# A hybrid RWKV-7 and chunk-attention block on eight cores: tail weights loaded in the last iterations, part of the tail's work set between the last state steps

### Which function is being tuned?

```python
h = rms_norm(x, g_pre_mix)
p_rwkv, q, k, v, z_ga, z_gb = split(h @ w_in)
# RWKV-7: S_t = S_{t-1} diag(w_t) - (S_{t-1} kk_t)(kk_t a_t)^T + v_t k_t^T,  y_t = S_t r_t
y = group_norm(y, per head of 64) * lnx_w + lnx_b
y_a = (y + bonus * v) * (sigmoid(zg) @ gate_up)
y_b = chunk_attention(q, k, v, rel_bias)
mixed = sigmoid(z_ga) * (y_a @ w_branch_a) + sigmoid(z_gb) * (y_b @ w_branch_b)
x = x + rms_norm(mixed @ w_out, g_post_mix)
k_mem, v_mem = split(rms_norm(mem, g_mem) @ w_kv)          # 256 memory tokens, 4 heads of 128
x = x + rms_norm(cross_attention(rms_norm(x, g_pre_cross) @ w_q, k_mem, v_mem) @ w_o, g_post_cross)
x = x + rms_norm((silu(h @ w_gate) * (h @ w_up)) @ w_ffn_out, g_post_ffn)   # hidden width 2816
```

### What was edited?

The two activation buffers `act_hi` and `act_lo` are no longer read after the last `av` product of pair 7. From then on the ring of the tail (now 8 slots) lies over `act_hi`, and over `act_lo` lie eight `wb` units and, once these are used, the four places for the high and the low parts of split units. The gate units use the ring's slots. The weights' split buffers take the transposed memory (`memT`).

- Iteration 8 loses mk, mv and mV. `wb` moves there from iteration 9, as two halves wbl and wbr of eight matmuls. l1 and l2 become plain products with `h_own`, like r. The gate product `gt` becomes its last step (slot 17). SP loads all `wb` units ahead of gate unit 10, then the tail's first units.
- Iteration 9 has as fillers the memory values (mv0 to mv7, six matmuls each, two a unit) and, for six of eight units, the first branch (`wa0` to `wa5`). ScalarE and VectorE split 14 tail units there. The group norm of pairs 0 to 6 (896 columns) runs beside them: sums and the reciprocal on VectorE, square and root on ScalarE, and seven element-wise operations on POOL. The result is transposed as yT0 (after mv7) and yT1 (after wa1).
- The tail starts with half of the memory keys (`mka`), the group norm of the last 128 columns, the last tile's transpose and the two last `wa` units (`wz`). The other memory keys stand after `wz` (`mkb`) and after `wo` (`mkc`). `mka` is 2 units of 24 matmuls, `mkb` and `mkc` are one each.

```diff
@@ tables of the order of work
-BLOCK_ORDER += [(f"{name}{h}", PAIRS) for name in ("mk", "mv") for h in range(MH)]
-PE_STATE_LAST = {**{n: [f"seq{n + 1}"] for n in range(12)}, 12: ["seq13", "seq14"], 13: ["yv"]}
+PE_STATE_LAST = {**{n: [f"seq{n + 1}"] for n in range(13)}, 13: ["seq14", "yv"]}
-PE_MEMORY = {8: ["mT0", "mT1"], 10: ["mk0", "mk1"], 11: ["mk2", "mk3"], 12: ["mv0", "mv1"], 14: ["mv2", "mv3"], 15: ["mV0"], 16: ["mV1"], 17: ["l1", "l2"]}
+PE_MEMORY = {8: ["mT0", "mT1"], 9: ["l1"], 11: ["l2"], 17: ["gt"]}
-PE_LAST = {n: [f"wb{n}"] for n in range(14)}
-PE_LAST.update({13: ["wb13", "wb14", "wb15"]})
+PE_GATES.update({9 + n: [f"wbl{2 * n}", f"wbl{2 * n + 1}"] for n in range(4)})
+PE_GATES.update({13: ["wbr0", "wbr1"], 14: ["wbr2", "wbr3"], 15: ["wbr4", "wbr5"], 16: ["wbr6", "wbr7"]})
+PE_LAST = {n: [f"mv{n}"] for n in range(8)}
+PE_LAST.update({7: ["mv7", "yT0"], 8: ["wa0"], 9: ["wa1", "yT1"], 10: ["wa2"], 11: ["wa3"], 12: ["wa4"], 13: ["wa5"]})
+PARTS = {"k": 8, "v": 8, "ak": 4, "av": 4, "ga": 8, "gb": 8, "wbl": 8, "wbr": 8, "mv": 8, "wa": 6}
+UNCOUNTED = ("wa", "mv")
+GATE_UNITS, B_UNITS = 16, 8
...
+UNITS = [("mv", 4), ("wa", 6), ("mka", 2), ("wz", 2), ("mkb", 1), ("wo", 8), ("mkc", 1), ("cq", 4), ("co", 4)]
+UNITS += [(f"f{n}{s}", 4) for n in range(FFN // FN) for s in "gu"] + [("fd", FFT)]
+RING, SPLIT_RING = 8, 4
+MIX_SPLITS = [[0, 1], [2], [3]] + [[]] * 12
+for slot, used in {3: 0, 5: 1, 6: 2, 8: 3, 9: 4, 10: 5, 11: 6, 12: 7, 13: 8, 14: 9}.items():
+    MIX_SPLITS[slot] = SPLITS_AFTER.get(used, [])
+MIX_SPLIT_COUNT = max(k for ks in MIX_SPLITS for k in ks) + 1
+MIX_LOADED = RING + SPLIT_UNITS[MIX_SPLIT_COUNT - 1] + 1
...
+def high_of_unit(e, act, k):
+    u = SPLIT_UNITS[k]
+    act.wait_ge(e.u_in[u % RING], 16 * (u // RING + 1))
+    if k >= SPLIT_RING:
+        act.wait_ge(e.u_done, SPLIT_UNITS[k - SPLIT_RING] + 1)
+    e.nc.scalar.activation(e.u_whi[:, k % SPLIT_RING, 0:width_of(u)], e.ring[:, u % RING, 0:width_of(u)], ACT.Copy).then_inc(e.u_high, 1)
+def low_of_unit(e, vec, k):
+    u = SPLIT_UNITS[k]
+    part = slice(0, width_of(u))
+    vec.wait_ge(e.u_high, k + 1)
+    e.nc.vector.tensor_tensor(e.u_wlo[:, k % SPLIT_RING, part], e.ring[:, u % RING, part], e.u_whi[:, k % SPLIT_RING, part].bitcast(F32), ALU.subtract).then_inc(e.u_low, 1)
...
@@ steps_at
+    if i > PAIRS and slot < 14:
+        return state[:1] + filler + state[1:]
@@ hybrid_block
+        e.hi, e.lo = (e.placed(n, [P, KT, SEQ], wide + k * KT * SEQ * 4, F32R) for k, n in enumerate(("act_hi", "act_lo")))
+        e.ring = e.placed("ring", [P, RING, SEQ], wide)
+        e.b_ring = e.placed("b_ring", [P, B_UNITS, SEQ], wide + RING * SEQ * 4)
+        e.u_whi, e.u_wlo = (e.placed(n, [P, SPLIT_RING, SEQ], wide + (RING + k * SPLIT_RING) * SEQ * 4, F32R) for k, n in enumerate(("unit_hi", "unit_lo")))
+        e.w_hi, e.w_lo = (e.placed(n, [P, SPLITS, KT, P], split + k * SPLITS * KT * P * 4, F32R) for k, n in enumerate(("w_hi", "w_lo")))
+        e.memT = [e.placed(n, [P, KT, MEM], split + k * KT * MEM * 4, F32R) for k, n in enumerate(("memory_hi", "memory_lo"))]
+        e.hid = e.placed("ffn_hidden", [P, FFN], split)
+        e.z = e.placed("row", [P, 6, SEQ], rows)
+        e.yhi, e.ylo = (e.placed(n, [P, KT, P], rows + k * SEQ * 4, F32R) for k, n in ((1, "y_hi"), (2, "y_lo")))
+        e.lnw, e.gate, e.bonus_v = e.z[:, 0], e.z[:, 3], e.z[:, 5]
@@ mix_phase: tables of ScalarE and VectorE
-VEC_MEMORY = {3: ["mean"], 4: ["factor"], 8: ["mT0", "mT1"], 17: ["l1", "l2"]}
+VEC_MEMORY = {3: ["mean"], 4: ["factor"], 8: ["mT0", "mT1"], 9: ["l1"], 11: ["l2"], 14: ["wbl"], 17: ["y sum", "y mean"]}
+VEC_LAST = {0: ["wbr"], 1: ["y var", "y ms"], 2: ["y rs"], 8: ["yT0"], 9: ["yT1"]}
+ACT_LAST = {0: ["gt", "y square"], 1: ["y root"], 8: ["mv", "yT0"], 9: ["yT1"]}
+Y_STEPS = ["sum", "mean", "center", "square", "var", "ms", "rs", "scale", "gain", "add", "gated"]
+ACT_MEMORY = {0: ["load"], 2: ["squares"], 3: ["root_of_mean"], 4: ["ga"], 5: ["scaled"], 8: ["gb", "mT0", "mT1"], 9: ["l1"], 11: ["l2"]}
@@ SP of mix_phase
+                product_done(sp, ("aq", "r")[u], PAIRS - 1)
+            elif u == RAWS:
+                product_done(sp, "av", PAIRS - 1)
+            elif u >= RAWS + RING:
+                gate_unit_used(sp, u - RING)
...
-            if BLOCK_ORDER[b] == ("mk0", PAIRS):
-                for u in range(GATE_UNITS):
+            if BLOCK_ORDER[b] == ("l1", PAIRS):
+                for u in range(RAWS + RING):
                     load_gate_unit(u)
-                for u in range(GATE_UNITS - GATE_RING, GATE_UNITS - GATE_RING + RAWS):
+                for n in range(B_UNITS):
+                    sp.dma_start(e.b_ring[:, n], d["mix_units"][GATE_UNITS + 2 * (n % 4) + n // 4]).then_inc(b_in, 16)
+                for u in range(RAWS + RING, GATE_UNITS):
+                    load_gate_unit(u)
+                for u in range(RAWS):
                     gate_unit_used(sp, u)
...
+        product_done(sp, "TV", PAIRS)
+        sp.dma_start(gup[0][:], d["gate_up2"][:, 0]).then_inc(gup_in, 16)
+        product_done(sp, "mT1", PAIRS)
+        taken_out(sp, "sc", PAIRS)
+        sp.dma_start(gup[1], d["gate_up2"][:, 1]).then_inc(gup_in, 16)
+        for u in range(RING):
+            gate_unit_used(sp, u + 10 if u + 10 < GATE_UNITS else u + RAWS)
+            load_unit(e, sp, u)
+        product_done(sp, "mT1", PAIRS)
+        sp.dma_start(lnb[:], bass.AP(tensor=d["g_rows"].tensor, offset=ROW_LNB * D, ap=[[0, P], [1, D]])).then_inc(rows_in, 16)
+        product_done(sp, "F", PAIRS)
+        product_done(sp, "ownF", PAIRS)
+        sp.dma_start(e.lnw, bass.AP(tensor=d["g_rows"].tensor, offset=ROW_LNW * D, ap=[[0, P], [1, D]])).then_inc(ln_in, 16)
+        for u in range(RING, MIX_LOADED):
+            load_unit(e, sp, u)
@@ POOL of mix_phase
+        y_done("mean")
+        tt(y_heads(y_wide), y_heads(y_wide), each(e.gst[:, 0, 0:of_y], N), ALU.add).then_inc(e.y, 1)
+        taken_out(pool, "bon", PAIRS)
+        filled_with(pool, "H", PAIRS)
+        tt(y_heads(e.bonus_v), y_heads(e.v_own[:]), each(e.bonus[:], N), ALU.mult).then_inc(e.bonus_made, 1)
+        pool.wait_ge(rows_in, 16)
+        pool.wait_ge(e.bonus_made, 1)
+        tt(e.bonus_v, e.bonus_v, lnb[:], ALU.add).then_inc(e.bonus_made, 1)
+        y_done("rs")
+        tt(y_heads(y_wide), y_heads(y_wide), each(e.gst[:, 3, 0:of_y], N), ALU.mult).then_inc(e.y, 1)
+        pool.wait_ge(ln_in, 16)
+        y_done("scale")
+        tt(y_wide, y_wide, e.lnw[:, 0:(PAIRS - 1) * P], ALU.mult).then_inc(e.y, 1)
+        pool.wait_ge(e.bonus_made, 2)
+        y_done("gain")
+        tt(y_wide, y_wide, e.bonus_v[:, 0:(PAIRS - 1) * P], ALU.add).then_inc(e.y, 1)
+        taken_out(pool, "gt", PAIRS)
+        y_done("add")
+        tt(y_wide, y_wide, e.gate[:, 0:(PAIRS - 1) * P], ALU.mult).then_inc(e.y, 1)
@@ TensorE of mix_phase
+            if product == "wa":
+                u = FIRST["wa"] + int(name[2:])
+                taken_out(pe, "gt", PAIRS)
+                taken_out(pe, "yT0" if u < FIRST["wa"] + 4 else "yT1", i)
+                k = (u - FIRST["wa"]) // 2
+                split_product(e, pe, u, e.ps[(u - FIRST["wa"]) % 2], lambda kt: (e.yhi[:, kt], e.ylo[:, kt]), HALF, (2 * k, 2 * k + 1), 0, KT - 1).then_inc(e.u_done, 1)
+                return
+            if product == "mv":
+                n, t = int(name[2:]) // 2, int(name[2:]) % 2
+                if name == "mv0":
+                    taken_out(pe, "H", PAIRS)
+                last = split_product(e, pe, FIRST["mv"] + n, e.ps[4 + t], lambda kt: tuple(w[:, kt, t * P:(t + 1) * P] for w in e.memT), HALF, (2 * n, 2 * n + 1), 0, KT - 1)
+                if t:
+                    last.then_inc(e.u_done, 1)
+                return
@@ ScalarE and VectorE of mix_phase, in the last iteration
+                if i > PAIRS:
+                    if slot == 0:
+                        product_done(act, "wbr", PAIRS)
+                    for k in MIX_SPLITS[slot] if slot < len(MIX_SPLITS) else ():
+                        high_of_unit(e, act, k)
+                    for name in ACT_LAST.get(slot, ()):
+                        memory(name, i)
+                if i > PAIRS:
+                    for k in MIX_SPLITS[slot] if slot < len(MIX_SPLITS) else ():
+                        low_of_unit(e, vec, k)
+                    for name in VEC_LAST.get(slot, ()):
+                        memory(name, i)
@@ TensorE of tail_phase
+            memory_keys("mka", 0)
+            pe.wait_ge(y_gated, 1)
+            tr(e.ps[7][:, 0:P], y7, e.ident).then_inc(yT_mm, 1)
+            pe.wait_ge(yT_lo, 1)
+            for n in range(2):
+                unit(FIRST["wz"] + n, n, place(0), HALF, (KT - 2, KT - 1), 0, KT - 1)
+            memory_keys("mkb", 4)
             transposed(mixed, merged, 0, mT_mm, 2)
             gemm("wo", 2, place(0), KT, mT_lo)
+            memory_keys("mkc", 6)
...
@@ ScalarE of tail_phase
```

(16 more changed lines are left out.)

476 lines of the change are left out of this document (249 added, 227 removed).

### Where does the old version spend its time?

The page is one execution under the profiler, slowest core; times in us unless marked ns, Lnnn a source line. Parts: engine busy times, 40 slices in busy tenths (PEclk is TensorE's granted clock), DMA queues, the critical chain, the costliest instruction groups (busy, mean ns, idle before and its releaser), DMA issues. The chain is left out here.

```text
span 950.7 us, 20192 instructions; the slowest of 8 cores (937.0 to 950.7 us)
## 1 busy us (share of the span) xinstructions
PE 850.7 (89%) x8590; PEld 676.9 (71%) x8590; DVE 590.1 (62%) x1122; ACT 454.0 (48%) x669; POOL 134.3 (14%) x58
## 2 busy tenths in 40 slices
PE   1799999999999999999999999989894666699986
PEld 2578788688688678679679679448741544399975
DVE  2516686785785786686686686456114773278875
ACT  5435563464463463453553562444302454267764
POOL 0222213113113112112112111006302000000000
PEclk9899999999999999999999999999995777778888
DMA  8322313202203203202202203744707980479992
GB/s 246 117 72 85 105 40 94 87 26 93 88 26 93 88 26 92 90 26 91 91 26 81 73 24 102 222 133 123 233 1 230 326 271 0 122 220 326 322 332 85
DMA packets 37801, 117.05 MB, mean 123 GB/s; under 512 B 4016, under 2 KB 5056, under 8 KB 37584
## 3 DMA queue, kind: packets, MB, share of 16 engines
q1 hardware_dynamic: 31360, 101.07, 33.2%
q10 hardware_dynamic: 6352, 14.69, 5.1%
HBM read 115.17 MB, written 5.82 MB: 127 GB/s over the span
## 5 line engine op out<-in xcount | busy, mean ns | idle before, releaser
L593 PE MATMUL banks<-act_hi,w_hi 128*128 128x512 f32 (+2 forms) x608 | 228.3, 376 | 10.5 <-PEq L232 6.8
L595 PE MATMUL banks<-act_hi,w_lo 128*128 128x512 f32 (+2 forms) x608 | 209.8, 345 | 1.4 <-issue 1.4
L594 PE MATMUL banks<-act_lo,w_hi 128*128 128x512 f32 (+2 forms) x608 | 209.4, 344 | 0.0
L552 POOL TENSOR_TENSOR w_lo<-w_raw,w_hi 128x1024 fp32r<-128x1024 f32 x41 | 98.4, 2402 | 503.6 <-ACT w_hi L838 503.6
L593 PEld LDWEIGHTS banks<-act_hi,w_hi 128*128 128x128 f32 x608 | 115.3, 190 | 41.2 <-issue 18.4
L1587 DVE TENSOR_TENSOR tail_w_low<-tail_w_ring,tail_w_high 128x704 fp32r<-128x704 f32 (+1 forms) x106 | 108.0, 1023 | 34.9 <-ACT tail_w_high L1486 33.6
L595 PEld LDWEIGHTS banks<-act_hi,w_lo 128*128 128x128 f32 x608 | 115.3, 190 | 13.5 <-issue 1.6
L594 PEld LDWEIGHTS banks<-act_lo,w_hi 128*128 128x128 f32 x608 | 115.8, 191 | 9.7 <-issue 1.9
L1486 ACT ACTIVATE tail_w_high<-tail_w_ring 128x704 fp32r<-128x704 f32 (+1 forms) x106 | 95.3, 899 | 55.4 <-PE banks L1385 46.4
L1172 DVE TENSOR_TENSOR lane_products<-a_lanes,inverse_lanes 128x126 f32<-128x126 f32 (+22 forms) x248 | 79.2, 319 | 5.4
L1075 DVE SCALAR_TENSOR_TENSOR state<-banks,chunk_decay,chunk_add 128x64 f32<-128x64 f32 x112 | 31.8, 283 | 76.2 <-PE banks L612 76.2
(11 more groups left out here) (282 smaller groups left out, 1464.6 us busy)
## 6 DMA issues: line engine op xcount, KB each, us to landing
w_raw<-in_wblocks SPq DMA_DIRECT2D x59, 512.0 KB, 4.2
tail_w_ring<-in_units SPq DMA_DIRECT2D x46, 512.0 KB, 9.0
tail_w_ring<-in_ffn_units SPq DMA_DIRECT2D x64, 352.0 KB, 6.0
bias_scratch<-ext_scratch SPq DMA_DIRECT2D x8, 640.0 KB
bias<-bias_scratch ACTq DMA_DIRECT2D x8, 640.0 KB, 4.8
x_tok<-in_x_win SPq DMA_DIRECT2D x8, 512.0 KB, 12.2
w_raw<-in_mix_units SPq DMA_DIRECT2D x8, 512.0 KB, 5.4
tail_gain_rows<-in_g_rows ACTq DMA_DIRECT2D x7, 512.0 KB, 12.4
```

The source lines that it names most:

```text
L552: tt(wlo[:, n % SPLITS], loaded(pool, *SPLIT_BLOCKS[n]), whi[:, n % SPLITS].bitcast(F32), ALU.subtract).then_inc(w_lo, 1)
L593: mm(to, whi[:, s, kt], e.hi[:, kt, cols], start=kt == 0, stop=False)
L594: mm(to, whi[:, s, kt], e.lo[:, kt, cols], start=False, stop=False)
L595: last = mm(to, wlo[:, s, kt], e.hi[:, kt, cols], start=False, stop=kt == KT - 1)
```

### How fast was the old version?

| | |
|---|---|
| median of 3 runs | 956.95 us (952.15 to 958.03) |
| the profiled execution | 952.65 us |
| its span, slowest core (3) | 950.7 us |
| spans of the 8 cores | 937.0 to 950.7 us |
| TensorE busy in the span | 850.7 us (89%) |
| VectorE, ScalarE, POOL busy | 590.1, 454.0, 134.3 us |

### Faster or slower?

The kernel now needs 1.2% less time.

The changed kernel takes 943.88 us in the median, the kernel before on the same chip 957.49 us: a ratio of 0.9884, 95% interval 0.9856 to 0.9912, so 1.2% faster. The profiled executions took 942.81 us after and 952.65 us before, 9.8 us apart. I predicted 941 us with a range of 926 to 955. In some executions cores of one die (0 to 3 or 4 to 7) run at a lower clock and end later (two of the changed kernel's six, 969 and 991 us, and one of six before, 1016 us): the medians hold them, the ratios and intervals don't, and bonus_halves, where cores 6 and 7 were so in the profiled execution, is read on core 1 of the other die.

The account below looks back on a forecast made before the run. TensorE all but saturated in iterations 1 to 7, then 44.1 us of loads and narrow VectorE work from Y to the merge. Terms -11.3 + 5.0 + 14.2 - 24.5 + 1.0 = -15.6 us gave 941 us, range 926 to 955.

Parts of the forecast that it names:

- Part 1: Iteration 8, TB to the end of H: removed work shortens 44.5 us to 33.2, saving 11.3 us.
- Part 2: Iteration 8: gate unit 10 arrives late behind the wb units, +5.0 us (3.3 wait, 1.7 clock), bounds 0 and +9.
- Part 3: Iteration 9, H to Y: waits for GpSimd's norm and blocked low parts, 44.9 us against 30.7, +14.2; bounds 38.0 and 61.
- TensorE's own walk: Step-by-step schedule of iteration 9 from H: mv0 at 6.0 us, mv7 done at 25.0, wa0 at 31.6.
- Part 4: Y to the merge: 19.6 us instead of 44.1, saving 24.5; bounds 15.5 and 24 us.
- Part 5: Behind the merge: low 18, copy of the keys, warmer wo and shorter ring, together +1.0 us, between -2 and +3.
- A: Rival, chance 0.20: gate unit in time, POOL and VectorE don't block each other, clock stays up; -30.2 us, 927 us.
- B: Rival, chance 0.13: iteration 9 runs at the lower clock, product steps 2.6 instead of 1.39 us; 956 us.
- C: Rival, chance 0.07: iteration 9's split-weight ring doesn't run ahead, 4.3 us a step; 960 to 977, middle 969 us.
- D: Rival, no chance given: hidden layer waits for weights, so moved work doesn't shorten the whole; costs 1.6 us, 943 us.
- a sign of being wrong: No pause at unit 10, 1.39 us product steps throughout with Y before 715, or ScalarE awaiting weights in the hidden layer.
- what would show it: H 6 us earlier, Y some 8 later, merge near 743; pauses at unit 10 and yT0, low parts slow beside POOL.

Follow-up runs that it names:

- bonus_halves: gate_first, pool_halves, low_first and tail_order together, three gain rows loaded later, GpSimd's bonus rows also in halves; ratio 0.9684 to the kernel before.
- gate_first: Changed kernel with SyncE issuing all sixteen gate units before the eight wb units; 934.2 us, ratio 0.981 to the kernel before.
- pool_narrow: Changed kernel with GpSimd's seven group norm operations on 128 columns only, the rest left out; median 936.1 us, ratio 0.9827 to the kernel before.
- low_first: Changed kernel with VectorE making low part 0 right behind H's copy, ahead of the group norm's first sum; ratio 0.9866 to the kernel before.
- pool_halves: Changed kernel with GpSimd's last four norm operations in two column halves, yT0 waiting for the first only; ratio 0.9833 to the kernel before.
- tail_order: Changed kernel with splits, gain row loads and merge reordered between Y and wo; median 938.1 us, ratio 0.9819 to the kernel before.
- apart: Changed kernel with iteration 9's mv, yT and wa products all behind seq14, not between state steps; median 945.5 us, ratio 0.9934 to the kernel before.

### Why the prediction held, and where it missed

The time was met, 943.9 us for 941, but part of that is luck. The sum stood for a difference of -15.6 us, and the profiled executions, from which it was worked out, differ by 9.8, the ratio is worth some 11. The 4.3 us that the forecast added for the step from the profiled execution to the median hid more than half of that: after the change the median lay 1.1 us above the profiled execution. Of the five terms three came within 1.2 us; the two others, parts 2 and 5, were 3.5 and 2.1 us too low. Point by point:

- **Part 1**, the removed work: TB to H 32.0 us for 33.2. Right.
- **Part 2**, the late gate unit: the right cause at the right unit, mis-sized. I had 3.3 us of wait and 1.7 us of clock; it was 5.51 and 2.9 (unit 10's product 3.75 for 1.88, the next 2.79 for 1.88, a seq 0.48 for 0.33): +8.5, just inside my 0 to +9. The step that missed is "at 330 GB/s this takes 30.2 us". The rate was 333 and 338 GB/s only from 616 us on; in the three windows before it was 258, 308 and 329, though the DMA share was 0.90 to 1.03. The mean of 592 to 624 us is 307 GB/s, by which the 9.96 MB take 32.4 us and, with the 1.5 us of latency that no run shows by itself, the unit is there at 625.9, where I had 623.7 and it was 626.0. gate_first shows that the pause and the clock behind it, 8.3 us, were the order of the queue.
- **Part 3**, H to Y: 45.9 for 44.9, and GpSimd's chain, counted from H, held: reciprocal 16.2 (16.8), its end 27.8 (28.4), wa0 31.6 (31.6). TensorE's own walk did not, and its marks agree by luck. mv0 came at 7.5 us for 6.0, since GpSimd's bonus began ahead of low part 0 and not behind it; the first two steps then ran at the lower clock (6.0 us for both instead of 3.7), where I had none; and the pauses at the following low parts, 1 to 3 us in half of the first eight steps, never came: between mv0 and mv7 TensorE has no wait. So mv7 was done at 24.4 (25.0). By the Trainium skill, SBUF — State Buffer, Who interferes with whom, two SBUF operands on VectorE and GpSimd's reads exclude each other; the traces agree, with 5.97 against 2.35 us for two low parts, and 1.43 against 0.47 us on the other side. Its price on the path I put at 4.5 us, and no run isolates it: GpSimd's work and the blocking together gave 4.5 us on one core and 6.1 to 7.3 on seven (pool_narrow), order alone gave 3.0 (low_first), and not waiting for columns that aren't needed 4.2 (pool_halves). A part of what the walk called blocking was order.
- **Part 4**, Y to the merge: 20.2 for 19.6, with its pieces: boundary 3.3 (3.1), memory keys 7.3 (7.5), the last tile 2.8 (2.8), `wz` 4.3 (3.8), splits ahead of the merge 2.5 (2.4). Right; tail_order shows that 8.8 of these 20 were only order.
- **Part 5**, behind the merge: +3.1 for +1.0, over the end of my bounds. Low part 18 cost 0.93 as I had it (merge to `wo` 4.53; before 3.60). The copy of the keys cost nothing: the pause of TensorE behind `wo` and mkc stayed where it was. The remaining 2.2 us are two later stretches. `wo` to the hidden layer took 67.9 us before and takes 69.1 now (820.24 - 751.17), the hidden layer to the end 119.5 and 120.6. Timelines of TensorE, first the kernel before, then after: the scores of the cross-attention, the first product of the hidden layer, and the last transposes behind it:

```profile
797.89 1.99 PE L1430 MATMUL banks<-mem_k,tail_cross_q_T 128*128 128x256 f32 x8 [0.69 <-ACT tail_cross_q_T L1540]
...
831.17 0.66 PE L1383 MATMUL banks<-tail_w_high,tail_act_high 128*128 128x352 f32 x1 [0.56 <-DVE tail_act_low L1600]
...
908.25 0.64 PE L1452 MATMUL banks<-consts,tail_ffn_hidden 128*128 128x128 f32 x3 [3.42 <-DVE tail_ffn_hidden L1706]
```

```profile
785.14 3.58 PE L1603 MATMUL banks<-mem_k,tail_cross_q_T 128*128 128x256 f32 x8 [0.69 <-ACT tail_cross_q_T L1706]
...
820.24 0.66 PE L209 MATMUL banks<-unit_hi,y_hi 128*128 128x352 f32 x1 [0.56 <-DVE y_lo L1762]
...
898.41 0.90 PE L1625 MATMUL banks<-consts,ffn_hidden 128*128 128x128 f32 x3 [4.43 <-DVE ffn_hidden L1857]
```

  The first stretch, +1.1, is for the most part clock: the scores took 3.58 us at a granted clock of 0.53 and before 1.99 at 1.00, +1.6; `cq` gives 1.1 back (8.8 us for 9.9), and `wo` and `co` add 0.4 and 0.2. The second is the last pause, 4.43 for 3.42 us. The timeline of ScalarE after, a high part of `fd`:

```profile
891.27 1.06 ACT L191 ACTIVATE unit_hi<-ring 128x1024 fp32r<-128x1024 f32 x1 [0.77 <-DMA ring<-in_units]
```

  ScalarE waits 0.77, 0.38 and 0.20 us for weights here (before 0.28 and 0.17), and VectorE's four low parts stand ahead of the product that TensorE waits for. So part of the weight stream's price that I bounded by 1.6 us is there. How much of it is the shorter ring stays open: no run tried a ring of nine, over the eight cores this pause is 3.1 to 5.1 us before and 3.4 to 5.6 after, and merge to the end spans 185.7 (apart, core 6) to 195.2 us (pool_halves, core 5) among profiles in which nothing there was edited, with TensorE's granted clock differing from run to run.

Of the rivals, A (no wait, no blocking) failed by the 5.51 and the 5.97 us. B and C failed by the product steps at 1.85 us between 694 and 705 us and from 717 us on, the price of a product and its seq at full clock. D, the hidden layer that takes the gain back, was there in small: 1.01 of DMA share again, and behind the merge ScalarE waited for weights seven times, 2.75 us in all (before twice, 0.45), which I had named as a sign of being wrong; but a merge 13.0 us earlier still gave a span 9.9 us shorter. Of what would show it: H came 4 and not 6 us earlier, Y 11 and not 8 us later, and the merge at 746.6 and not 743; the low parts beside GpSimd, the pause at unit 10 and the one at yT0 were there.

### What carries over to other kernels?

When a load is moved, look at what is queued behind it rather than at its bytes: eight units, first wanted over 20 us later than the one behind them, cost 8 us and more, and exchanging two loops gave it back. When work is put between the steps of a chain, the gain lies in what leaves the chain behind it; what decides inside is which operation each in-order engine meets first (a low part behind a state behind a gate product, a merge behind a split), and a wait for a whole tensor of which a half is needed. Such orders can be read off the idle times in one timeline: four of them here were worth 20 us more, 0.967 against 0.988, where the change itself gave 11.

### What did the runs show of the hardware that I had not expected?

TensorE's granted clock isn't only at one of its two levels, full or half. In gate_first core 6 fell to 0.81 with TensorE busy all the time, and stayed; columns as above, windows of core 6:

```profile
616.00:624.00 8.00, 8.00 (x40) 3.93 (x40) 4.93 (x19) 4.77 (x5) 0.00 (x0) 1.00 1.01 338
...
648.00:656.00 8.00, 8.00 (x93) 4.86 (x93) 3.73 (x6) 1.17 (x3) 0.00 (x0) 0.81 0.97 295
656.00:664.00 8.00, 8.00 (x149) 5.08 (x147) 0.38 (x1) 1.65 (x4) 0.00 (x0) 0.81 0.18 53
```

A product of two 512-column matmuls (x4) took 2.39 us there and 1.98 on core 3 of the same run, and from TB to H core 6 needed 34.8 us, core 3 30.3. It is also the 0.81 of the hidden layer in the earlier trace rows and after. The Trainium skill, TensorE: Matmul & The Clock Gate, Seeing it yourself, has such a state: a current limit that takes a whole die to 13/16 of the clock once three of its cores run dense matmuls. The value agrees (0.8125). The whole die doesn't. Core 5 is on core 6's die, and these are its windows in the same run, the second of them the hidden layer:

```profile
640.00:660.00 20.00, 17.95 (x213) 12.36 (x214) 12.99 (x34) 6.24 (x13) 0.00 (x0) 1.00 0.87 261
820.00:880.00 60.00, 55.94 (x333) 51.73 (x332) 50.08 (x66) 44.68 (x66) 0.00 (x0) 1.00 0.99 314
```

It kept 1.00 at 640 to 660 us, where cores 6 and 7 had 0.85, and in the hidden layer all eight cores of gate_first kept 1.00, while all eight of the changed kernel had 0.79 to 0.87. So a core can't be told its clock from its neighbours'; what decides isn't shown. It makes the slowest core another one: gate_first's core 3 ended at 921.6 us, the kernel at 933.3. A term read on one core should be checked on a second. And the full clock buys little where the DMA share is 0.99: TensorE then has pauses, 55.9 of 60 us busy. On gate_first's core 3 ScalarE waited 20 times for weights behind the merge, 10.7 us in all, and the stretch was still short, 187.3 us.

The blocking between VectorE and GpSimd is mutual, and in these rows the later one waits: the low part begun at 696.51 us took its 1.22 us, GpSimd's 128 columns begun at 696.56 took 1.43 for 0.47 alone. And a state step of two engines with nothing between costs 0.87 us, at TensorE's lower clock (seq 0.48 instead of 0.33).
